# Splitting the division of the gated heads, and placing the last head's norm, gate and end of the key choice inside the first attention pair

### Which function is being tuned?

```python
# third block, for 512 tokens
hm  = num / maximum(abs(den), exp(-m_t))          # per gated head: num = scores @ V, den = row sums of the scores
hm  = rms_norm(hm, mlstm_norm)                    # per head of 128
hm  = sigmoid(m_o) * hm                           # the gate
_, idx = lax.top_k(score, 128)                    # the choice of keys, per query
p   = softmax(where(valid, q @ k[idx] * 64**-0.5 + rel_bias, -inf))
ha  = p @ v[idx]                                  # eight heads, taken in four pairs
x   = x + concatenate([hm, ha]) @ w_out
x   = x + ffn(rms_norm(x))
```

### Which lines change?

VectorE's division of a head is split: the two maxima (`dve_head_divisor`) still come first, then the next head's first product, and only then the reciprocal and the product (`dve_head_divide`). One round of the key choice less is done beside each head. The last head's norm matmul, square, root and final scaling move into the first attention pair, on all three engines; the attention's first scores wait for head 2 instead of head 3. The mask is written block by block (`dve_choose`), the last three rounds and the mask of the last query block fall inside the first pair, and the gate comes at the end of that pair. The sigmoid is now followed by a load of the exp and log table. The output projection's parts 0 to 3, which were all prepared ahead of the first pair, are prepared two by two beside pairs 1 and 2. A placeholder tile in the memory plan keeps attention buffers off the last head's tiles.

```diff
...
@@ -487,7 +488,9 @@
                     self.ml = ml = new(st2, pick=[4 * P], mub=[T], md=[TT, P], thr=[T], E=[2, T], hm=[T], rstd=[T])
                     ml["mub"], ml["thr"] = (ml["mub"][:], ds["q"][:, 1, :]), (ml["thr"][:], ds["k"][:, 1, :])
                 with ExitStack() as st2:
-                    ds.update(new(st2, S=[2, T], E=[2, T], PT=[2, T], st=[2, 4], o=[2, P]))
+                    ds.update(new(st2, S=[2, T], E=[2, T], PT=[2, T]))
+                    new(st2, last_head=[2, T])
+                    ds.update(new(st2, st=[2, 4], o=[2, P]))
         with ExitStack() as st:
             self.f3 = swiglu(st, True)
 
@@ -2463,21 +2466,25 @@
         dve, step, sel, top = self.dve, self.s["dve_step"], self.l3["sel"], self.l3["top"][:]
         for n in range(1, TT):
             work = sel[:, n, 0:(n + 1) * P]
-            for _ in range(TOPK // 8):
+            for k in range(TOPK // 8):
                 dve.wait_ge(*step.latest())
                 dve.max(top, work).then_inc(*step.mark())
                 dve.wait_ge(*step.latest())
-                dve.match_replace(work, top, work, TAKEN).then_inc(*step.mark())
+                dve.match_replace(work, top, work, TAKEN).then_inc(*step.mark("chosen", n, k))
+                self.rounds_done += 1
                 yield
 
-    def dve_chosen(self):
+    def dve_choose(self, rounds, n):
+
         dve, step, sel = self.dve, self.s["dve_step"], self.l3["sel"]
-        dve.wait_ge(*step.latest())
-        for n in range(1, TT):
+        while self.rounds_done < n * TOPK // 8:
+            next(rounds)
+        if n == 0:
+            dve.tensor_copy(sel[:, 0, 0:P], self.c("causal")).then_inc(*step.mark("sel", 0))
+        else:
             work = sel[:, n, 0:(n + 1) * P]
-            dve.tensor_scalar(work, work, 0.5 * TAKEN, NEG, ALU.is_gt, ALU.mult).then_inc(*step.mark())
-        dve.tensor_copy(sel[:, 0, 0:P], self.c("causal")).then_inc(*step.mark("sel"))
-        dve.wait_ge(*step.latest())
+            dve.wait_ge(*step("chosen", n, TOPK // 8 - 1))
+            dve.tensor_scalar(work, work, 0.5 * TAKEN, NEG, ALU.is_gt, ALU.mult).then_inc(*step.mark("sel", n))
 
 
 
...
@@ -2686,8 +2689,11 @@
                 self.mm(num[:, j * P:T], b["MV"][:, j, hd * P:(hd + 1) * P], sc[:, 0:W], j == 0, j == TT - 1)
                 self.mm(den[:, j * P:T], self.c("ones"), sc[:, 0:W], j == 0, j == TT - 1).then_inc(*s["mixed"].mark("m", hd, j))
                 if hd and j == 0:
-                    norm(hd - 1)
-        norm(3)
+                    self.pe_head_norm(hd - 1)
+
+    def pe_head_norm(self, hd):
+        self.pe.wait_ge(*self.s["squared"]("m", hd))
+        self.mm(self.head_banks(hd)[1][:], self.c("ones"), self.ml["thr"][hd % 2]).then_inc(*self.s["summed"].mark("m", hd))
 
     def act_mlstm_heads(self):
         act, s, b, c = self.act, self.s, self.l3, self.ml
...
@@ -2736,8 +2734,14 @@
             if hd < 3:
                 opening(hd + 1)
             yield 2
-        square(3)
-        root(3)
+
+    def act_head_square(self, hd):
+        self.act.wait_ge(*self.s["dve_step"]("hm", hd))
+        self.act.activation(self.ml["thr"][hd % 2], self.ml["hm"][:], ACT.Square).then_inc(*self.s["squared"].mark("m", hd))
+
+    def act_head_root(self, hd):
+        self.act.wait_ge(*self.s["summed"]("m", hd))
+        self.act_root(self.ml["rstd"][:], self.head_banks(hd)[1][:], 1.0 / P, 1e-6, "m", hd)
 
     def dve_mlstm_heads(self, rounds):
         dve, s, b, c, step, hm = self.dve, self.s, self.l3, self.ml, self.s["dve_step"], self.ml["hm"]
@@ -2759,43 +2763,50 @@
             dve.wait_ge(*s["exped"]("m", hd, j))
             dve.scalar_tensor_tensor(E, self.bank[6 + j % 2][:, 0:W], HD ** -0.5, E, ALU.mult, ALU.mult).then_inc(*s["multiplied"].mark("m", hd, j))
 
-        def divide(hd):
-            (num, den), thr = self.head_banks(hd), c["thr"][hd % 2]
-            dve.wait_ge(*s["mixed"]("m", hd, TT - 1))
-            dve.scalar_tensor_tensor(thr, den[:], -1.0, thr, ALU.mult, ALU.max).then_inc(*step.mark())
-            dve.wait_ge(*step.latest())
-            dve.tensor_tensor(thr, den[:], thr, ALU.max).then_inc(*step.mark())
-            dve.wait_ge(*step.latest())
-            dve.reciprocal(thr, thr).then_inc(*step.mark())
-            dve.wait_ge(*step.latest())
-            dve.tensor_tensor(hm[:], num[:], thr, ALU.mult).then_inc(*step.mark("hm", hd))
-
-        def final(hd):
-            dve.wait_ge(*s["rooted"]("m", hd))
-            dve.scalar_tensor_tensor(self.mix3[:, hd, :], hm[:], self.col("mlstm_norm_3", hd), c["rstd"][:], ALU.mult, ALU.mult).then_inc(
-                *step.mark("head", hd))
-
         opening(0)
         for hd in range(4):
+            if hd:
+                self.dve_head_divisor(hd - 1)
+            multiply(hd, 0)
             yield 2
-            multiply(hd, 0)
+            if hd:
+                self.dve_head_divide(hd - 1)
             yield 2
             multiply(hd, 1)
             more(2)
             yield 1
             multiply(hd, 2)
             if hd:
-                final(hd - 1)
+                self.dve_head_final(hd - 1)
             more(2)
             yield 1
             multiply(hd, 3)
             if hd < 3:
                 opening(hd + 1)
-            more(1)
-            divide(hd)
             more(2)
             yield 1
-        final(3)
+        self.dve_head_divisor(3)
+
+    def dve_head_divisor(self, hd):
+
+        dve, s, den, thr, step = self.dve, self.s, self.head_banks(hd)[1], self.ml["thr"][hd % 2], self.s["dve_step"]
+        dve.wait_ge(*s["mixed"]("m", hd, TT - 1))
+        dve.scalar_tensor_tensor(thr, den[:], -1.0, thr, ALU.mult, ALU.max).then_inc(*step.mark())
+        dve.wait_ge(*step.latest())
+        dve.tensor_tensor(thr, den[:], thr, ALU.max).then_inc(*step.mark("divisor", hd))
+
+    def dve_head_divide(self, hd):
+        dve, num, thr, step = self.dve, self.head_banks(hd)[0], self.ml["thr"][hd % 2], self.s["dve_step"]
+        dve.wait_ge(*step("divisor", hd))
+        dve.reciprocal(thr, thr).then_inc(*step.mark())
+        dve.wait_ge(*step.latest())
+        dve.tensor_tensor(self.ml["hm"][:], num[:], thr, ALU.mult).then_inc(*step.mark("hm", hd))
+
+    def dve_head_final(self, hd):
+        dve, s, c = self.dve, self.s, self.ml
+        dve.wait_ge(*s["rooted"]("m", hd))
+        dve.scalar_tensor_tensor(self.mix3[:, hd, :], c["hm"][:], self.col("mlstm_norm_3", hd), c["rstd"][:], ALU.mult, ALU.mult).then_inc(
+            *s["dve_step"].mark("head", hd))
 
     def pe_beside_heads(self):
         pe, s, h = self.pe, self.s, self.l3["h"]
@@ -2836,6 +2847,7 @@
 
         self.act.wait_ge(*self.s["scaled"]("og", 3))
         self.act.activation(self.l3["og"][:], self.l3["og"][:], ACT.Sigmoid).then_inc(*self.s["act_step"].mark("og"))
+        self.act_log_and_exp()
 
     def dve_gated_heads(self):
         dve, s = self.dve, self.s
@@ -2856,13 +2868,17 @@
         return self.dve_qkv("a", pair, b["k"][:, par, :], b["V"][:, par, :, :], width=HD, rstd=(self.l3["rstd"][:], self.l3["rt"][:]),
                             banks=(2, 1) if pair else (3, 3))
 
-    def dve_dsa(self):
-        pipeline(4, self.dve_dsa_attend, self.dve_dsa_qkv)
+    def dve_dsa(self, rounds):
+        pipeline(4, lambda pair, par: self.dve_dsa_attend(pair, par, rounds), self.dve_dsa_qkv)
 
 
 
     def out_part(self, part, k):
         return self.o3["first"][part][:, k, :] if k < 6 else self.l3["h"][part][:, k - 6, :]
+
+    def parts_beside(self, pair):
+
+        return ((), (0, 1, 4), (2, 3, 5), (6,))[pair]
 
     def act_out_part(self, k):
         act, s = self.act, self.s
@@ -2935,16 +2951,21 @@
         pe.wait_ge(*s["moved"]("a", "q", pair))
         pe.wait_ge(*s["copied"]("a", "v", pair))
         if pair == 0:
-            pe.wait_ge(*s["dve_step"]("hm", 3))
-            pe.wait_ge(*s["rooted"]("m", 3))
+            pe.wait_ge(*s["dve_step"]("hm", 2))
+            pe.wait_ge(*s["rooted"]("m", 2))
         scores(0)
         yield 2
+        if pair == 0:
+            self.pe_head_norm(3)
         for i in range(TT):
             if i + 1 < TT:
                 scores(i + 1)
             for e in (0, 1):
                 pe.wait_ge(*s["exped"]("a", pair, i, e))
                 self.transposes(self.bank[6 + e], b["E"][:, e, :], i + 1).then_inc(*s["turned"].mark("a", pair, i, e))
+            if pair == 0 and i == 0:
+                pe.wait_ge(*s["dve_step"]("hm", 3))
+                pe.wait_ge(*s["rooted"]("m", 3))
             yield 1
             if i:
                 pe.wait_ge(*s["moved"]("a", "o", pair, i - 1))
@@ -2968,12 +2989,16 @@
                 act.wait_ge(*s["masked"]("a", pair, i, e))
                 act.activation(b["E"][:, e, 0:W], b["S"][:, e, 0:W], ACT.Exp, bias=b["st"][:, e, 1:2]).then_inc(*s["exped"].mark("a", pair, i, e))
 
-        for k in range(4) if pair == 0 else (pair + 3,):
+        if pair == 3:
+            self.act_slot()
```

(39 more changed lines are left out.)

### Where does the old version spend its time?

How to read it: one execution, slowest core, us unless ns; L and a number is a source line. 1 busy time by engine, 2 the same in 40 slices (tenths; PEclk the granted TensorE clock), 3 DMA queues, 4 the chain that set the end, 5 groups by cost and what they waited for, 6 DMA issues and landing times.

```text
span 2998.9 us, 37712 instructions
## 1 busy us (share of the span) xinstructions
PE 2831.1 (94%) x15800; PEld 2258.9 (75%) x15800; DVE 1274.2 (42%) x2058; ACT 1059.8 (35%) x1613; POOL 1214.1 (40%) x1012
## 2 busy tenths in 40 slices
PE   7999989989989999899989999999989979999998
PEld 5888856679768888688868888888746646788886
DVE  3232055474452320556124443254435776466621
ACT  4222244632442222333233332333344333444422
POOL 5444542230244445455443333433443212455553
PEclk9999999999999999999999999999999989999999
DMA  3222312120022223222211132232211101122222
GB/s 140 99 99 82 101 56 71 53 71 4 30 70 99 99 82 101 84 99 98 99 44 64 62 107 71 82 95 79 95 70 62 62 29 50 66 89 99 94 93 80
DMA packets 39770, 234.57 MB, mean 78 GB/s; under 512 B 4264, under 2 KB 4520, under 8 KB 19120
## 3 DMA queue, kind: packets, MB, share of 16 engines
q1 hardware_dynamic: 37104, 224.66, 22.1%
q10 hardware_dynamic: 2496, 7.50, 0.8%
HBM read 227.86 MB, written 4.28 MB: 77 GB/s over the span
## 4 chain that ended last, share of the span: by engine, by line
PE 84%; DVE 9%; ACT 3%; POOL 2%; issue 1%; DMA 0%; SPq 0%; ACTq 0%; DVEq 0%; POOLq 0%
PE bank L343 82%; PE bank L361 2%; POOL slot_lo L329 1%; DVE h_lo L569 1%; DVE x L583 1%; ACT slot_hi L317 1%; POOL acc L1963 1%; DVE y L581 1%; DVE S L3000 0%; DVE S L3003 0%; DMA slot<-in_wstream 0%; DVE st L3005 0%; ACT L516 0%; DVE qk L2520 0%; DVE AR L581 0%
## 5 line engine op out<-in xcount | busy, mean ns | idle before, releaser
L329 POOL TENSOR_TENSOR slot_lo<-slot,slot_hi 128x512 fp32r<-128x512 f32 (+2 forms) x964 | 1150.1, 1225 | 1712.7 <-ACT slot_hi L317 1712.7
L343 PE MATMUL bank<-h_hi,slot_hi 128*128 128x512 f32 (+1 forms) x1544 | 630.0, 408 | 69.3 <-DVE h_lo L569 37.3
L317 ACT CAST slot_hi<-slot 128x1024 fp32r<-128x1024 f32 (+2 forms) x482 | 426.3, 933 | 539.6 <-PE bank L343 532.8
L343 PE MATMUL bank<-h_lo,slot_hi 128*128 128x512 f32 (+1 forms) x1544 | 611.7, 396 | 0.0
L343 PE MATMUL bank<-h_hi,slot_lo 128*128 128x512 f32 (+1 forms) x1544 | 611.4, 396 | 0.0
L343 PEld LDWEIGHTS bank<-h_hi,slot_hi 128*128 128x128 f32 (+1 forms) x1544 | 294.0, 190 | 166.5 <-issue 61.2
L343 PE MATMUL bank<-xs_hi,slot_hi 128*128 128x512 f32 x896 | 365.2, 408 | 14.5 <-DVE xs_lo L569 14.4
L343 PE MATMUL bank<-xs_hi,slot_lo 128*128 128x512 f32 x896 | 351.2, 392 | 0.0
L343 PE MATMUL bank<-xs_lo,slot_hi 128*128 128x512 f32 x896 | 350.2, 391 | 0.0
L343 PEld LDWEIGHTS bank<-h_hi,slot_lo 128*128 128x128 f32 (+1 forms) x1544 | 294.4, 191 | 65.5 <-issue 0.9
L343 PEld LDWEIGHTS bank<-h_lo,slot_hi 128*128 128x128 f32 (+1 forms) x1544 | 294.6, 191 | 61.3 <-issue 3.5
(11 more groups left out here) (429 smaller groups left out, 3413.3 us busy)
## 6 DMA issues: line engine op xcount, KB each, us to landing
slot<-in_wstream SPq DMA_DIRECT2D x159, 1024.0 KB, 4.9
slot<-in_wstream SPq DMA_DIRECT2D x48, 704.0 KB, 4.2
slot<-in_wstream SPq DMA_DIRECT2D x33, 512.0 KB, 3.6
group_natural<-O ACTq DMA_DIRECT2D x1, 2112.0 KB, 13.1
O<-group_natural ACTq DMA_DIRECT2D x4, 528.0 KB, 11.1
x<-in_x SPq DMA_DIRECT2D x2, 1024.0 KB, 10.3
skew<-bias_by_distance ACTq DMA_DIRECT2D x1, 2048.0 KB, 10.6
out_x<-x SPq DMA_DIRECT2D x2, 1024.0 KB, 4.4
```

What stands on the lines that cost most here:

```text
L317: act.copy(self.slot_hi[n % 2][:, half], self.slot[n % 2][:, half]).then_inc(*self.s["slot_hi"].mark(n, k))
L329: ins = pool.tensor_tensor(self.slot_lo[n % 2][:, piece], self.slot[n % 2][:, piece], self.slot_hi[n % 2][:, piece].bitcast(F32), ALU.subt ...
L343: return self.pe.matmul(out, w, rhs, start=start, stop=stop, skip_group_check=True)
```

### What were the times without the change?

| what | value |
|---|---|
| time, median of 3 runs | 2997.71 us (2997.66 to 3001.47) |
| the profiled execution's own time / its span | 3000.19 us / 2998.9 us |
| TensorE (PE) busy over the span | 2831.1 us, 94% |
| VectorE (DVE) busy | 1274.2 us, 42% |
| ScalarE (ACT) busy | 1059.8 us, 35% |
| chain that ended last, by engine | PE 84%, DVE 9%, ACT 3%, POOL 2% |
| mean granted TensorE clock | 0.978 |
| 2398 to 2424 us of the span: PE busy, clock | 20.52 of 26 us, 0.87 |
| 2449 to 2485 us: PE busy, DVE busy, clock | 25.49 and 26.49 of 36 us, 0.81 |
| 2505 to 2550 us: PE busy, clock | 41.44 of 45 us, 1.00 |

### Faster or slower?

Faster: a run takes 0.79% less time than it did.

The kernel takes 2977.7 us (2975.31 to 2979.11), against 2998.92 us before, where one more run has joined the three: a ratio of 0.9921, 95% interval 0.9908 to 0.9935. Its profiled execution took 2978.92 us, with a span of 2977.5 us.

A forecast was written before the change was run, and what follows sets the result against it. The prediction took TensorE to bound the kernel, waiting for VectorE where the change acts. 14 us from the heads plus 6 us from their end make 20 us: 2977.5 us, between 2971 and 2986.

The forecast's parts named there:

- The heads' sum: Gated heads: 10 us of TensorE waits and 4 us of slow matmuls gone, 14 us together.
- the 11.2 us of stops: TensorE after each of the first three heads: 10 us of waits go, about 1 us stays in the second head.
- matmuls that no longer run slow: TensorE behind the three stops: slow matmuls, estimated at 5 us over the three heads, of which 4 us go.
- The reason given for the stops: First three heads: with the product ahead of the reciprocal, multiply and gate scaling no longer wait for its 3.35 us.
- The rival of the norm matmuls: Stops return in full at norm matmuls, some 13 us moved work outweighs the tail's 11 us: 3004 us; slower 0.02.
- The end of the heads: From the heads' end through the first pair: logits about 11 us earlier, 4 to 5 us back, 6 us left.
- The first logits start 10.4 us earlier: End of the heads: only last division, a copy and the mask precede the first attention logits, about 11 us earlier.
- what comes back inside the first pair: First attention pair, VectorE: wait for last root, final scaling, three rounds of 1.5 us, last mask cost 4 to 5 us.
- Gate and output parts: Ends of the attention pairs: the moved gate and output parts mostly fit in idle time there.

### Why was the prediction right, and where it was not?

The main cause of the 21 us lies in the gated heads: before, TensorE stopped after each of the first three gated heads for 2.91, 5.48 and 2.84 us until VectorE had worked off what it had in front of the product of the next head's first scores or of the scaling of the gate's projection, and ran at a granted clock of 0.91 over these heads; after, one stop of 0.78 us is left, and the clock is 1.00. With the old order put back in these heads alone, the stretch from head 0 to the second attention pair grew from 104.04 to 119.67 us, 15.6 of the 23.8 us that the change took out of it (the unchanged code on both sides happened to run 2.4 us longer in the execution after). The other 8.2 us come from the end of the heads, where the last norm, the gate and four output parts no longer stand ahead of the first attention logits: with these put back alone the stretch was 113.02 us, 9.0 us longer. The last rounds of the key choice, the mask and the sigmoid stayed moved in that run; by difference their move alone gains nothing and costs some 0.8 us.

- **The heads' sum was right, 14 us predicted, 15.6 us measured.** Of the 11.2 us of stops 10.45 us went (10 predicted), and the remaining 5.1 us are matmuls that no longer run slow (4 predicted): TensorE was busy 63.60 us over the heads before and 58.49 us after, for the same matmuls.
- **The reason given for the stops was only a part of it.** The prediction had product and gate scaling wait "for the 3.35 us reciprocal" and counted on the split of the division alone. It left out that two rounds of the key choice, 2.5 to 3.0 us, stood behind the division too, and that the diff moves them ahead of it and the gate's scaling behind the product. TensorE has some 6.5 us of projections behind heads 0 and 2, and 3.8 us behind head 1. With the whole division ahead of the product, but rounds and gate scaling moved, heads 0 and 2 did not stop at all and only head 1 did, 3.03 us; the stretch was 3.7 us longer. With the division split but the rounds in front of the product it was 4.7 us longer. Either move, together with the gate's scaling behind the product (which was not tried apart), keeps two thirds or more of the 15.6 us; what counts is the sum on VectorE against the work that TensorE has meanwhile.
- **The rival of the norm matmuls was real, though small.** As its strongest way to a slower kernel the prediction named stops that come back in full at the norm matmuls, because the division comes later. With the rounds in front of the product just this appears, 1.63 and 1.57 us in heads 0 and 2. In the kernel after, the norm matmuls of the first three heads start without a wait that the trace marks.
- **The end of the heads: 6 us predicted, 8.2 us measured.** The first logits start 10.4 us earlier (11 predicted); the mis-sized term is what comes back inside the first pair, 4 to 5 us predicted, 2.15 us measured. The moved work is all there, some 7 us of VectorE's time: the three rounds and the last mask 4.6 us, the wait for the last root 1.71 us and the last scaling 0.75 us. VectorE is busy 26.4 us in the pair instead of 18.5 us, but part of this falls where it used to wait for TensorE, and the clock in the pair is 0.95 instead of 0.90; how the 5 us divide between the two was not tried.
- **Gate and output parts did fit,** as predicted, into the ends of the pairs: ahead of the second pair's first logits VectorE waited 1.90 and 1.89 us for TensorE before and 0.26 us after, with the gate and two more parts in their place, and behind these logits 0.49 us are lost in all. With only the last norm put back ahead of the pair the stretch grew by 3.8 us in one execution, so gate and output parts are worth the other 5.2 of the 9.0 us.
- **That the time was met within 0.2 us is partly luck:** heads and end were each taken some 2 us too small, and in the profiled execution the unchanged code was 1.9 us slower ahead of them and 0.5 us slower behind.

### What carries over to other kernels?

Before a slow instruction is blamed for a stop, add up everything that stands on that engine between the two events, and compare it with what the waiting engine can do meanwhile: moving any part may clear the stop, and the cheapest move may be one of work that nobody waits for. At the border of two stages, let only what the next stage reads stand ahead of its first instruction, and look at the end of its first round for idle time that takes the rest.

### What did the runs show of the hardware?

A stop of TensorE costs more than its length: the three stops of 11.2 us had 5 us of slow matmuls behind them. Behind the stop of 5.48 us in the kernel before, matmuls of 512 columns start 0.426 us apart at a granted clock of 0.50 and later 0.227 us apart at 1.00, the levels of 1.2 and 2.4 GHz. The Trainium skill, "TensorE: Matmul & The Clock Gate", section "Wait — 56ns, not 53.3ns?", has 426.7 and 215.7 ns for the two levels; the trace agrees with the first and is some 5% above the second.

ScalarE's timeline after: the sigmoid's table load and the load back to exp and log now stand ahead of its 3.50 us wait for the last head's division.

```profile
2433.45 1.28 ACT L2849 ACT_TABLE_LOAD   x1
2434.74 1.92 ACT L2849 ACTIVATE og<-og 128x2048 f32<-128x2048 f32 x1
2436.69 1.28 ACT L519 ACT_TABLE_LOAD   x1
```

In the kernel before, the load back stood ahead of the first exp.

```profile
2467.31 1.28 ACT L2969 ACT_TABLE_LOAD   x1
2468.61 0.40 ACT L2969 ACTIVATE E<-S,st 128x128 f32<-128x128 f32 x1
```

A switch of tables costs 1.29 to 1.30 us here, from the load's start to the activation's. The Trainium skill, "ScalarE: Activation LUTs", section "What ACT_TABLE_LOAD costs", gives about 1283 ns for the load, with which the trace agrees, and about 1380 ns of drain on top, which these rows do not show. On VectorE the reciprocal of 128x512 took 3.34 us, 4.8 times the 0.69 us of a product of the same size.
